# A hybrid encoder block on eight cores: the last tile's gates, residual and output weights get buffers of their own, and its projections are woven into the down projection of the tile before

**Trace summary.** How to read it: one execution, slowest core, us unless ns; L and a number is a source line. 1 busy time by engine, 2 the same in 40 slices (tenths; PEclk the granted TensorE clock), 3 DMA queues, 4 the chain that set the end, 5 groups by cost and what they waited for, 6 DMA issues and landing times.

```text
span 2513.0 us, 55028 instructions; the slowest of 8 cores (2494.6 to 2513.0 us)
## 1 busy us (share of the span) xinstructions
PE 2393.1 (95%) x17232; PEld 1210.5 (48%) x17232; DVE 1093.6 (44%) x2218; ACT 1285.5 (51%) x2233; POOL 496.8 (20%) x710
## 2 busy tenths in 40 slices
PE   6999989899999999999999999999999999999798
PEld 3555444344455554544554455445544554555243
DVE  3444111013444554455445545554555464445432
ACT  2332265555566566655655565566556655654111
POOL 2111101022221321122122302220222032112200
PEclk9999999999999999999999999999999999999899
DMA  9889478965586563355335533643364356332632
GB/s 204 148 188 178 119 187 173 191 178 187 202 165 162 168 225 117 108 188 201 113 128 194 188 110 113 230 161 111 123 234 144 116 164 235 111 108 89 210 134 101
DMA packets 153374, 402.52 MB, mean 160 GB/s; under 512 B 16288, under 2 KB 58528, under 8 KB 151056
## 3 DMA queue, kind: packets, MB, share of 16 engines
q1 hardware_dynamic: 107136, 308.49, 37.4%
q0 software_dynamic: 45968, 90.51, 17.6%
HBM read 362.20 MB, written 88.64 MB: 179 GB/s over the span
## 4 chain that ended last, share of the span: by engine, by line
PE 86%; DMA 8%; DVE 2%; issue 2%; ACT 2%; POOL 1%; SPq 0%; ACTq 0%; DVEq 0%; POOLq 0%
PE psf L1147 25%; PE psf L1048 13%; PE psf L1162 12%; PE psf L1009 7%; PE psf L1102 6%; PE psf L1126 5%; DMA g_scr<-gst 4%; PE psf L1114 4%; PE psf L970 2%; PE psf L955 2%; PE psf L967 2%; PE psf L943 2%; PE psf L1019 2%; DMA sgG<-g_scr 1%; DMA Wqb<-w_qb 1%
## 5 line engine op out<-in xcount | busy, mean ns | idle before, releaser
L1234 ACT ACTIVATE Pt<-psf,cst 128x512 bf16<-128x512 f32 x1160 | 721.6, 687 | 274.8 <-PE psf L1009 178.3
L1147 PE MATMUL psf<-mT,Wr 128*128 128x512 bf16 x2816 | 665.1, 381 | 8.2 <-DVE tg L1480 3.1
L1147 PEld LDWEIGHTS psf<-mT,Wr 128*128 128x128 bf16 x2816 | 255.6, 98 | 345.2 <-issue 88.5
L1048 PE MATMUL psf<-kvv,Pt 128*128 128x129 bf16 x5664 | 406.1, 221 | 14.5 <-ACT Pt L1234 7.7
L1048 PEld LDWEIGHTS psf<-kvv,Pt 128*128 128x128 bf16 x5664 | 354.8, 98 | 123.8 <-issue 48.1
L1237 ACT ACTIVATE Pt<-psf 128x512 bf16<-128x512 f32 x444 | 245.9, 599 | 261.9 <-DVE psf L1366 122.8
L1162 PE MATMUL psf<-Wr,hidT 128*128 128x512 bf16 x1408 | 334.0, 380 | 2.0 <-DVE yT L1446 1.8
L1366 DVE SCALAR_TENSOR_TENSOR psf<-wtab,psf 128x512 f32<-128x512 f32 x256 | 165.7, 689 | 226.6 <-PE psf L1009 226.5
L1102 PE MATMUL psf<-Zt,Wg 128*128 128x512 bf16 x1024 | 242.7, 386 | 11.5 <-ACT gst L1252 10.5
L1009 PE MATMUL psf<-qs,kvk 64*128 64x512 bf16 x708 | 216.9, 384 | 9.0 <-ACT Pt L1234 8.5
L1009 PE MATMUL psf<-qn,kvk 64*128 64x512 bf16 x708 | 217.1, 384 | 4.0 <-ACT Pt L1234 2.2
(11 more groups left out here) (125 smaller groups left out, 2208.5 us busy)
## 6 DMA issues: line engine op xcount, KB each, us to landing
Wr<-w_scr SPq DMA_DIRECT2D x320, 512.0 KB, 4.5
g_scr<-gst SPq DMA_DIRECT2D x128, 256.0 KB, 5.4
sgG<-g_scr SPq DMA_DIRECT2D x64, 512.0 KB, 11.1
w_scr<-w_units POOLq DMA_DIRECT2D x40, 512.0 KB, 18.5
kvv<-v_scr POOLq DMA_DIRECT2D x16, 1032.0 KB, 7.9
xt<-x SPq DMA_DIRECT2D x32, 512.0 KB, 9.7
kvk<-k_scr POOLq DMA_DIRECT2D x32, 512.0 KB, 6.1
h<-x SPq DMA_DIRECT2D x32, 512.0 KB, 6.5
```

What stands on the lines that cost most here:

```text
L1048: ins = pe.matmul(PS3[:, 4 + qb // 2, at:at + 129], lhsT=pt[:, qb * 128:(qb + 1) * 128], rhs=va, start=(x["first"] and qb in (0, 2)), stop ...
L1147: ins = pe.matmul(bank(rbank(name)), lhsT=w[:, c * 256 + f % 2 * 128:c * 256 + (f % 2 + 1) * 128], rhs=mT[:, c, :], start=(c == 0), stop=( ...
L1234: act.activation(out=Pt[u["e"] % 8][:, :], in_=bank(u["bank"]), func=AF.Exp, scale=0.125, bias=cst[:, col:col + 1]).then_inc(a_p, 1)
```

**Starting point.**

| | us |
|---|---|
| median of 3 runs | 2527.25 |
| the runs | 2522.36 to 2528.57 |
| the profiled execution, its own time | 2514.51 |
| its span, slowest core (4) | 2513.0 |
| spans of all cores | 2494.6 to 2513.0 |
| PE busy in it | 2393.1 (95%) |
| VectorE, ScalarE, GpSimd busy | 1093.6, 1285.5, 496.8 |

**Computes.**

```python
def mixer_block(h, ...):
    proj = h @ w_in                     # qa ka va | qb kb vb | ga gb
    y_a = differential_attention(...)   # 4 heads of 2 x 64, values of 128, ALiBi
    y_b = windowed_gqa(...)             # 8 heads, 2 key heads, window 128, sinks
    merged = jax.nn.sigmoid(ga) * (y_a @ w_ba) + jax.nn.sigmoid(gb) * (y_b @ w_bb)
    return merged @ w_o

def swiglu(h, w_gate, w_up, w_down):
    return (jax.nn.silu(h @ w_gate) * (h @ w_up)) @ w_down

h = h + mixer_block(rms_norm(h, norm_mix), ...)
h = h + swiglu(rms_norm(h, norm_ffn), w_gate, w_up, w_down)   # hidden width 2816
return rms_norm(h, norm_final)[:, 16:]
```

**Patch.**

- Five gate buffers `sg7` and a second residual `h1b` of tile 7 alone, where the buffers of keys, values and queries of branch A stand. They are loaded in a new step `x7`, which waits for the last `v` of the last head of branch A: five gates, then four blocks of x.
- Four buffers `W7` for tile 7's w_out, where Pt and the accumulators stand, loaded in a new step `w7` after the last `v` of all.
- The filler list: the second column half of tile 6's down projection, `("dn", 6, 1, ...)`, is taken out of tile 6's place. After tile 7's `Y` comes `last_fill`: that half and tile 7's `W` and `tr` in turns.
- `Y` of tile 7 no longer waits for the end of `dn` of tile 6. The Wr ring numbers units by their new order (`unit_at`), without tile 7's w_out. Shares (`part`): tile 6's filler has 148 steps instead of 172; what follows counts as due after all attention.
- The squares' semaphores count in order of steps (`squares`), as tiles 6 and 7 now alternate.

```diff
+def last_fill():
+    for f in range(8):
+        for br in range(2):
+            yield "Y", 7, f, br
+    def down(blk):
+        return [("dn", 6, 1, blk, k) for k in range(6)]
+    def out(blk):
+        return [("W", 7, blk, half, part) for half in range(2) for part in range(2)]
+    yield from down(0)
+    yield from out(0) + out(1)
+    yield from down(1)
+    yield from [("tr", 7, 0)] + out(2) + [("tr", 7, 1)] + out(3)
+    yield from down(2)
+    yield "tr", 7, 2
+    yield "tr", 7, 3
+    yield from down(3)
+    yield from [st for st in fill_steps(7) if st[0] in ("gu", "dn")]
...
@@ emit
+                            if (T, h) == (7, HEADS[-1]):
+                                self.later.insert(0, ("x7", 7))
...
+                        if x["i"] == 31:
+                            self.later.append(("w7", 7))
...
@@ may
-            return ("bt", st[1], 4 * st[1] + 3) in done and (st[1] == 0 or ("dn", st[1] - 1, 1, 3, 5) in done)
+            return ("bt", st[1], 4 * st[1] + 3) in done and (st[1] in (0, 7) or ("dn", st[1] - 1, 1, 3, 5) in done)
...
@@ build
-        fill = [st for T in range(-1, 8) for st in fill_steps(T)]
+        fill = [st for T in range(-1, 7) for st in fill_steps(T) if st[:3] != ("dn", 6, 1)]
+        fill += last_fill()
...
-        for T in range(-1, 8):
-            mine = list(fill_steps(T))
+        for T in range(-1, 7):
+            mine = [st for st in fill_steps(T) if st[:3] != ("dn", 6, 1)]
             part += [T + 1 + i / len(mine) for i in range(len(mine))]
+        part += [8.0] * (len(fill) - len(part))
...
@@ buffers
+    E = Arena(nc, area_a, SBUF_HI)
+    E.n = 500
+    sg7 = [E.alloc("sgG", [128, 2, 512], F32) for _ in range(5)]
+    h1b = E.alloc("h1", [128, 4, D], F32)
+    assert E.off <= qtb_at
+    E = Arena(nc, pt_at, SBUF_HI)
+    E.n = 600
+    W7 = [E.alloc("W7", [128, 2048], BF16) for _ in range(4)]
+    assert E.off <= yv_at
+    sgG += sg7
+    hres = [h1] * 7 + [h1b]
...
+    unit_at = {u: n for n, u in enumerate(
+        list(range(6 * UNITS + 36)) + list(range(7 * UNITS, 7 * UNITS + 4)) + list(range(6 * UNITS + 36, 7 * UNITS)) +
+        list(range(7 * UNITS + 8, 8 * UNITS)))}
...
@@ program_sync
+            elif k == "x7":
+                sp.wait_ge(t_pv, head_pv[7, HEADS[-1]])
+                for f in range(2, 7):
+                    load_gates(7, f)
+                for blk in range(4):
+                    load_x(7, blk)
+            elif k == "w7":
+                sp.wait_ge(t_pv, len(pvs))
+                sp.wait_ge(v_b, max(u["nb"] for u in units if u["bias"]))
+                sp.wait_ge(v_rr, 64)
+                sp.wait_ge(p_acc, 64)
+                for n in range(4):
+                    sp.dma_start(out=W7[n][:], in_=w_scr[4 + n]).then_inc(d_wo, 16)
-            if k == "dn" and st[2:] == (1, 3, 5) and st[1] < 7:
+            if k == "dn" and st[2:] == (1, 3, 5) and st[1] < 6:
```

More of the change, by code:

```diff
@@ L757, in build_nc @@
     acc = [A.alloc("acc", [128, 4, 129], F32) for _ in range(2)]
+    yv_at = A.off
     yv4 = A.alloc("yv4", [128, 4, 128], F32)
@@ L884, in unit @@
         return T * UNITS + 30 + half * 6 + k
+    unit_at = {u: n for n, u in enumerate(
+        list(range(6 * UNITS + 36)) + list(range(7 * UNITS, 7 * UNITS + 4)) + list(range(6 * UNITS + 36, 7 * UNITS)) +
+        list(range(7 * UNITS + 8, 8 * UNITS)))}
+    unit_no = {n: u for u, n in unit_at.items()}
+    squares = {}
+    for st in steps:
+        if st[0] in ("sq", "fsq"):
+            squares[st] = (sum(x[0] == "sq" for x in squares), sum(x[0] == "fsq" for x in squares))
     def scr_group(u):
@@ L1123, in program_tensor @@
                     pe.wait_ge(p_m, 8 * (T + 1))
-                w = weights(unit(T, "W", half, part))
+                if T < 7:
+                    w = weights(unit(T, "W", half, part))
+                else:
+                    pe.wait_ge(d_wo, 64)
+                    w = W7[2 * half + part]
                 for c in range(4):
@@ L1257, in program_scalar @@
                 if m > 0:
[L1258 to L1259 removed]
+                    act.wait_ge(a_sq2, squares[st][0])
+                    act.wait_ge(a_sqf, squares[st][1])
                 else:
                     act.wait_ge(a_sq, 33)
[L1262 removed]
+                act.activation(out=junk[:, :], in_=hres[T][:, blk, :], func=AF.Square, scale=1.0 / 32.0,
                                accum_out=stt[:, blk, 0:1]).then_inc(a_sq2, 1)
@@ L1274, in program_scalar @@
                 act.wait_ge(v_free, freed(("dn", T, 1, blk)))
-                act.wait_ge(a_sq2, 4 * T + 4)
+                act.wait_ge(a_sq2, squares[st][0])
                 if o > 0:
-                    act.wait_ge(a_sqf, o)
-                act.activation(out=junk[:, :], in_=h1[:, blk, :], func=AF.Square, scale=1.0 / 32.0,
+                    act.wait_ge(a_sqf, squares[st][1])
+                act.activation(out=junk[:, :], in_=hres[T][:, blk, :], func=AF.Square, scale=1.0 / 32.0,
                                accum_out=stt[:, 4 + blk, 0:1]).then_inc(a_sqf, 1)
@@ L1459, in program_vector @@
                 ve.wait_ge(d_x[blk], 16 * (T + 1))
-                ve.scalar_tensor_tensor(out=h1[:, blk, half * 512:(half + 1) * 512], in0=bank(rbank(st[:4])), scalar=0.5,
-                                        in1=h1[:, blk, half * 512:(half + 1) * 512], op0=ALU.mult, op1=ALU.add).then_inc(v_free, 1)
+                ve.scalar_tensor_tensor(out=hres[T][:, blk, half * 512:(half + 1) * 512], in0=bank(rbank(st[:4])), scalar=0.5,
+                                        in1=hres[T][:, blk, half * 512:(half + 1) * 512], op0=ALU.mult, op1=ALU.add).then_inc(v_free, 1)
             elif k == "rs":
```

54 lines of the change are left out of this document (35 added, 19 removed).

**Predicted.** PE, busy 95% of 2513.0 us, bounds the kernel, so only its idle time and half-clock stretches can shrink. 3.3 + 14.3 - 2.0 = 15.6 us off the median 2527.25 gives 2511.7 us, range 2500 to 2522.

**After the run.** Change in run time: -0.46%.

| | us |
|---|---|
| kernel before, median of 13 runs | 2522.62 |
| changed kernel, median of 13 runs | 2513.4 |
| ratio, changed over before, with its 95% interval | 0.9954 [0.9934, 0.9973] |
| profiled execution of the change, span of the slowest core (0) | 2498.6 |
| spans of all cores in it | 2478.0 to 2498.6 |

The ratio leaves out executions in which a die ran at a lower clock; the medians above it do not. It is 0.46% faster, 11.6 us on the 2522.62 (6.8 to 16.7). The forecast was 15.6 us, 0.62% of the 2527.25 us that stood as the median then. Its time, 2511.7 us, lies 1.7 us from the measured 2513.4. That is closer than the gain was, and partly luck: the kernel before came out 4.6 us faster than the median that the forecast started from, and the gain 4.0 us smaller.

The account below looks back on a forecast made before the run.

Parts of the forecast that it names:

- the early gates: In tile 7's Y stage, loading gates ahead removes PE's 8.38 us stall, leaving no wait over 3 us at Y.
- the give-back of attention: Beside tile 7's attention, 66 fewer matmuls shorten the stage by 14.3 us, less 2.0 us of waits for exponentials.
- the last one of the sum: Across cores: core 2 (6.8 us stall) and core 4 end together; the slowest core gains core 4's within a few tenths.
- The stretch: From the last attention matmul to gate and up: 61.8 us before, 60.0 us after the change.
- the wait for the yT copy: Before tile 7's first Y, PE waits 1.0 us (0.7 to 1.2) for VectorE's copy, its cover gone.
- Slow matmuls: At the start of gate and up, matmuls at half clock cost 1.5 us before, making 63.3 us with the stretch.
- "about 2 us" of such waits: Sign in the profile after: PE's waits for Pt in tile 7 sum to about 2 us.
- Rival B: Beside tile 7's attention, PE waits for exponentials, all 14.3 us are lost; 2524.0 us. Chance 0.13, with a good part of it.
- Rival A: Near Y's end, the gate of f = 7 arrives late, costing up to 6.1 plus 2.3 us; 2520.1 us. Chance 0.13.
- Rival C: From Y to gate and up, small gaps keep PE's clock at half, costing 43.6 us; 2555.3 us. Chance 0.04.
- the prediction's ground: Against a halved clock behind Y: the lower clock follows waits of 2.45 us and more, none of which is left.
- Edits at no cost: `x7` and `w7` add no bytes and their loads are covered; without branch B's attention the gates would be late as before.

Follow-up runs that it names:

- before_again: The kernel before, run once more with no edit; 405.3 us from tile 6's first Y to the end (median of the cores).
- e2: The changed kernel with the second half of tile 6's down in one piece behind Y, then W and transposes, no turns; 398.4 us from tile 6's first Y.
- e3: The changed kernel with the first half of tile 6's down projection behind tile 7's Y too; 398.0 us from tile 6's first Y to the end.
- e4: The changed kernel with tile 7's five gates and x issued only after the last attention matmul; 405.4 us from tile 6's first Y to the end.
- e8: The changed kernel without turns (half of down in a row behind Y) and with four PSUM banks behind attention; 389.3 us from tile 6's first Y.
- e1: The changed kernel's own buffers and early loads, but the filler in the order of the kernel before; 399.0 us from tile 6's first Y to the end.
- e7: Early gates in their own buffers, filler order of the kernel before, four PSUM banks behind attention; 392.8 us from tile 6's first Y to the end.
- e6: The kernel before with a ring of four PSUM banks instead of two behind attention; 396.9 us from tile 6's first Y to the end.
- e5: The changed kernel with a ring of four PSUM banks instead of two behind attention; 381.3 us from tile 6's first Y, ratio to the kernel before 0.9895.

**Why the prediction held, and where it missed.**

The direction, the early gates and the give-back of attention held. The gain was put at 15.6 us and came out as 12.5 on a typical core and as 11.6 (6.8 to 16.7) in the time. The step that missed is the last one of the sum: "with all else equal the two end together, and the slowest core's gain is core 4's within a few tenths". The sum is core 4's own: 409.1 - 393.2 is 15.9 us, a few tenths from the forecast. But the other seven cores of that execution had shorter stalls and took 405.0 to 406.4 in all. Core 2, which the step takes for as good as core 4, gains 13.2. With 393.2 from tile 6's first Y on, core 2 would have been the slowest, at 2498.1 us for the 2513.0 of core 4, so even in that execution the slowest core's gain is 14.9. The runs are other executions, though, and there core 4's stall does not come back: in before_again no core stalled for over 7.2 us, and the slowest was core 1, with 5.9. The 6.8 us of core 2 showed that the size of the stall differs from core to core, and the median core was the one to take.

Point by point:

1. *The stretch, forecast 60.0 us.* It was 59.5. Down to the first Y took 4.3 us for 4.5; Y to down 17.6 for 17.4; the wait for the yT copy 0.68 for 1.0; four waits at transposes 0.60, 0.74, 0.60 and 0.52 for 0.67 each. Before, it was 58.9 for the typical core, not the 61.8 that the prediction took from core 4. So the stretch got 0.6 us longer where the forecast had it 1.8 us shorter. With the slow matmuls of point 2 the gain behind attention is 1.1 us for 3.3.
2. *Slow matmuls, 1.5 us.* Gate and up to the end fell from 128.5 to 126.8, 1.7 us. e2 shows whose they are: with the transposes in a row they are back (128.5).
3. *Attention, 14.3 - 2.0 = 12.3 us.* It gave 11.8, so 2.5 us were lost. On core 0, from tile 6's first Y to the end of attention, PE's three longest waits were these:

```profile
PE psf L1074 <- ACT Pt L1306: 0.9, 1, 0.9
PE psf L1231 <- DVE h L1557: 0.8, 1, 0.8
PE psf L1158 <- DVE h L1557: 0.8, 1, 0.8
```

The wait for Pt (0.9 us) is new, and the wait of down for a bank at L1231 too (0.8); the third was there before. All of PE's waits in that stage sum to 5.2 us, where they were 3.2 on core 4 before. The 2.0 us were charged for Pt alone, and "about 2 us" of such waits was one of the signs; it was 0.9 to 1.1 us on every core. So the charge came out near its size partly by luck: less than half of the loss was waits for Pt, and the ring's share was not in the sum. e3 shows a loss of the same kind at a higher dose. Rival B is out as a whole: it would have kept all 14.3.
4. *Rival A, the gate of f = 7.* SyncE's rows on core 0 (start, length of the issuing, transfers) show the five gates, w_out, and the last gate. Then comes the landing of the six:

```profile
2283.19 2.23 SPq L1776 DMA_DIRECT2D sgG<-g_scr  x5
...
2312.48 2.26 SPq L1842 DMA_DIRECT2D W<-w_scr  x4
...
2320.83 0.32 SPq L1776 DMA_DIRECT2D sgG<-g_scr  x1
```

```profile
L1776 SPq DMA_DIRECT2D sgG<-g_scr x6: 319/425/439, 2283.2 to 2320.8; - x6
...
DMA to landing us min/median/max: 3.6/6.2/8.9
```

It was issued 4.3 us after the first Y (2320.83 - 2316.51) where I had 5.4, and the six landed in 3.6 to 8.9 us. Not a cause here; e4 shows what makes it one.
5. *Rival C, the clock.* With a wait of 0.25 us every 2.14 us Y ran at clock 1.00, and so did the 37.70 us behind it, with waits of up to 0.74 us. The rule of the Trainium skill ("TensorE: Matmul & The Clock Gate", section "A second HAM failure mode: psum-queue depth-cycling"), that small idles between groups which cycle through banks send the clock up and down, is not what this stretch shows: no row behind attention has a clock below 1.00 until PE's work is done. But the prediction's ground, that the lower clock follows waits of 2.45 us and more, was too strong. Beside attention, at 1667 us of the changed kernel's core 0, the clock fell too. Its window and the longest wait of PE between 1655 and 1674 us are these:

```profile
1667.50:1674.00 6.50, 5.63 (x24) 0.50 0.04 7
```

```profile
PE psf L1205 <- DVE hsb L1537: 1.3, 1, 1.3
```

The other waits there were 0.9 us or less. In e8, on the other hand, the transpose behind a wait of 3.37 us took 0.61 us, at clock 1.00. So rival C did not come, but the length of a single wait does not tell by itself when the clock falls.
6. *Edits at no cost.* `x7` was free: its first gate was issued 29 us before attention ended (2283.19 to 2312.24), and no wait for it shows. W starts without a wait too, at 2338.81, so `w7` was in time. The prediction adds that without the cover of branch B's attention the gates would be late as before. e4 took that cover away, and the five gates were in time; only the one of f = 7 was late.

Against before_again the change gives 12.1 us: the early gates 6.3 (e1), the half moved 0.6 more (e2 against e1), and the turns 5.2 (the change against e2). These shares hold for two banks. With four the same three steps give 4.1 (e7 against e6), 3.5 (e8 against e7) and 8.0 (e5 against e8), 15.6 in all.

What stays open: the remaining half us of attention's 2.5, for which no single wait stands, and why tile 6 starts 16 to 29 us apart on the cores of one execution, which run the same program.

**What to carry to other kernels.**

Where each core's own time at the start differs by more than the change is worth, price the change on the median core, and measure it between marks in the trace: here the median of such a length repeated within 0.5 us (405.7 and 405.3), while 13 runs of each kernel left 0.2% on either side of the ratio. A matmul moved from a full stage to a stage with gaps is worth the gaps that it covers, and here it cost about a fifth of its own time where it was cover before. And when a tail has PSUM banks that nobody uses any more, a ring of two should be counted out, wait by wait: here small ones, 0.25 us for two jobs and the like, summed to 12 us.

**What was not expected of the hardware.**

The gate of f = 7, 512 KB, landed within 8.9 us with ten such transfers (5 MB) issued shortly ahead of it in the change (core 0). In e4 (core 3) it took 17.4 us with nineteen (10 MB) ahead, while the core moved 385 GB/s between 2326 and 2338 us. Most of what stood ahead, x and the weights of W and down, was wanted only behind it. And gate and up, whose windows show PE busy 98% of the time, had 6% in it that busy time doesn't show: 0.2302 us a matmul with two banks and 0.2164 with four.
